# A recurrence with block-diagonal transition matrices and its decay sums on VectorE

**Profile.** How to read it: one execution, slowest core, us unless ns; L and a number is a source line. 1 busy time by engine, 2 the same in 40 slices (tenths; PEclk the granted TensorE clock), 3 DMA queues, 4 the chain that set the end, 5 groups by cost and what they waited for, 6 DMA issues and landing times. The chain is left out here.

```text
span 3902.1 us, 72125 instructions
## 1 busy us (share of the span) xinstructions
PE 3513.0 (90%) x30760; PEld 2119.7 (54%) x30760; DVE 1870.9 (48%) x3213; ACT 682.0 (17%) x1244; POOL 1139.1 (29%) x1734
## 2 busy tenths in 40 slices
PE   6999999999999789999999999989877777777776
PEld 3456666666666546666688888476332323333322
DVE  1334544544544448887840000055465565555645
ACT  2223223223223112122120000011110110100101
POOL 2044334335335301001000000024444444444443
PEclk9999999999999989999999999999999999999999
DMA  9323222222222247776654344459999999999998
GB/s 377 119 69 80 58 72 71 67 72 67 71 72 64 51 159 247 224 251 211 219 186 167 144 158 173 161 222 423 397 427 428 427 427 427 427 428 428 427 427 362
DMA packets 473537, 906.04 MB, mean 232 GB/s; under 512 B 85197, under 2 KB 307106, under 8 KB 404130
## 3 DMA queue, kind: packets, MB, share of 16 engines
q0 software_dynamic: 73728, 536.90, 32.7%
q1 hardware_dynamic: 307808, 318.46, 24.8%
q10 hardware_dynamic: 91714, 46.43, 4.1%
HBM read 889.04 MB, written 12.68 MB: 231 GB/s over the span
## 5 line engine op out<-in xcount | busy, mean ns | idle before, releaser
L2695 PE MATMUL ps<-w_slots,diag 128*128 128x512 f32 x1920 | 899.9, 616 | 250.2 <-DMA w_slots<-in_peer_v,ixv 216.5
L2695 PEld LDWEIGHTS ps<-w_slots,diag 128*128 128x128 f32 x1920 | 358.2, 195 | 789.8 <-issue 458.6
L1006 PE MATMUL ps<-hT,w_slots 128*128 128x512 f32 (+1 forms) x1536 | 619.8, 537 | 4.2 <-PEq L231 2.2
L1696 PE MATMUL ps<-hT,w_slots 128*128 128x256 f32 (+1 forms) x1504 | 497.6, 487 | 6.9 <-PEq L667 4.9
L2202 POOL DMA_INDIRECT w_slots<-in_peer_v,ixv x244 | 268.0, 1098 | 599.7 <-PE ps L2695 510.2
L2433 DVE SCALAR_TENSOR_TENSOR junk<-w_slots,hT 128x2048 f32<-128x2048 f32 x128 | 293.5, 2293 | 269.5 <-DMA w_slots<-in_peer_u,ixu 268.9
L2433 DVE SCALAR_TENSOR_TENSOR junk<-ybT,hT 128x2048 f32<-128x2048 f32 x128 | 293.4, 2292 | 250.9 <-DMA ybT<-in_peer_u,ixu 250.4
L1696 PEld LDWEIGHTS ps<-hT,w_slots 128*128 128x128 f32 x1504 | 284.2, 191 | 180.3 <-issue 159.3
L1006 PEld LDWEIGHTS ps<-hT,w_slots 128*128 128x128 f32 x1536 | 271.3, 190 | 173.7 <-issue 149.1
L736 POOL TENSOR_TENSOR Ypart<-Ym,Sm 128x126 f32<-128x126 f32 (+22 forms) x496 | 186.6, 376 | 484.8 <-DMA Sm<-s_blocks 447.2
L880 DVE SCALAR_TENSOR_TENSOR w_slots<-ps,em,w_slots 128x64 f32<-128x64 f32 x448 | 106.5, 279 | 305.6 <-PE ps L1075 305.6
(11 more groups left out here) (428 smaller groups left out, 4361.7 us busy)
## 6 DMA issues: line engine op xcount, KB each, us to landing
w_slots<-in_w_mod SPq DMA_DIRECT2D x128, 512.0 KB, 5.7
w_slots<-in_w_in SPq DMA_DIRECT2D x56, 1024.0 KB, 6.2
w_slots<-in_w_in ACTq DMA_DIRECT2D x44, 1024.0 KB, 7.5
w_mod_ring<-in_w_mod SPq DMA_DIRECT2D x16, 2048.0 KB, 11.9
w_slots<-in_w_in SPq DMA_DIRECT2D x7, 4096.0 KB, 12.6
w_slots<-in_w_branch_a SPq DMA_DIRECT2D x4, 4096.0 KB, 12.6
w_slots<-in_w_branch_b SPq DMA_DIRECT2D x4, 4096.0 KB, 12.9
w_slots<-in_w_out SPq DMA_DIRECT2D x4, 4096.0 KB, 12.6
```

What stands on the lines that cost most here:

```text
L1006: last = mm(ps[:, 4, t0:TOK], w[m % 2][:, k, :], hT[:, k, t0:TOK], start=(k == 0), stop=(k == KC - 1))
L1696: last = mm(out, w[m % SLOTS_W][:, k, :], hT[:, k, t0:TOK], start=(k == 0), stop=(k == KC - 1))
L2695: last = nc.tensor.matmul(ps[:, 4 * n + c, :], diag[:, k % 2, :], vb[k % NB][:, c * 512:(c + 1) * 512], start=False, stop=False)
```

**Starting point.**

| what | before |
|---|---|
| the profiled execution: its span beside the times of the runs | 3902.1 us; 3905.81, 3908.92, 3910.05 us (no time of its own is given for it) |
| TensorE busy in the span | 3513.0 us (90%) |
| VectorE busy in the span | 1870.9 us (48%) |
| ScalarE, GpSimd busy in the span | 682.0 us, 1139.1 us |
| a turn of the recurrence, from one `bonus` product (L1296) to the next | 782.42 to 856.24 us, 73.8 us |
| projection passes of 128x512 in a row (L1006) | four in 1.98 us, eight in 3.70 us: 0.43 us each |
| passes of 128x128 in a row (L1034) | four in 0.61 us, eight in 1.05 us: 0.11 us each |
| the two shifts of `k_s` on VectorE (L863, L868) | 0.84 and 0.82 us |
| copying 128x16 and 128x512 to `e_in` on ScalarE (L775, L776) | 0.20 and 0.59 us |

**Reference program.**

```python
def wkv7_scan(s0, r, decay, k, v, kk, kka, reverse):
    def step(state, inp):
        r_t, w_t, k_t, v_t, kk_t, kka_t = inp
        sa = jnp.einsum('bhvk,bhk->bhv', state, kk_t)
        state = state * w_t[:, :, None, :] - sa[..., None] * kka_t[:, :, None, :] + v_t[..., None] * k_t[:, :, None, :]
        return state, jnp.einsum('bhvk,bhk->bhv', state, r_t)
    ...
        w_log = -jax.nn.softplus(-(w0[d].astype(f32) + jnp.tanh(wd) @ w2[d].astype(f32))) - 0.5
        ...
        return heads(jnp.exp(-jnp.exp(w_log))), heads(a), heads(k_dir)
```

**Modification.** The transition matrices of two heads, which stood above each other in `Mt`, become the diagonal blocks of a 128x128 matrix whose other blocks are cleared once. A chain step is then one 128x128 by 128x64 product for each direction. The upper block is filled by VectorE as before (with the unit matrix added); the lower one is copied by ScalarE (`me`), and VectorE adds the unit matrix at the end of the turn (`mi`). The sums within chunks leave TensorE: VectorE makes them in place by five additions at distances 1, 2, 4, 8, 16 and one centring operation for each direction, placed between chain steps 9 and 14. The decay logits come in the layout channel by token, so that `decay_logit` is one product instead of four. The order of the exponentials changes, and the second works in place.

```diff
-        Mt, Ct = (held(n).rearrange("p (r t) -> p r t", r=4) for n in (4, 5))
+        Mt = flat_slots[:, 5 * KC * P:7 * KC * P].rearrange("p (r g c) -> p r g c", r=4, g=8)
+        Ct = held(5).rearrange("p (r t) -> p r t", r=4)
...
+                nc.gpsimd.memset(Mt[:, :, :, :], 0.0).then_inc(cleared, 1)
+                pool.wait_ge(cleared, 1)
...
                 def exps(d, p):
-                    act.wait_ge(*PA.by(f"cs{d}", p))
-                    need(act, GA, f"rr{d}", p - 1)
-                    need(act, VA, "em2", p - 1)
-                    edge = chunked(ps[:, 7, :])[:, :, (CH - 1) * (1 - d):(CH - 1) * (1 - d) + 1]
+                    act.wait_ge(*VA.by(f"cs{d}", p))
+                    edge = e_at(d)[:, :, (CH - 1) * (1 - d):(CH - 1) * (1 - d) + 1]
+                    nc.scalar.activation(chunked(eng[:, d, :]), e_at(d), ACT.Exp, scale=-DECAY).then_inc(*AA.did(f"n{d}"))
                     nc.scalar.activation(e_in[:, d, :, d * CH:d * CH + 1], edge, ACT.Exp, scale=-DECAY).then_inc(*AA.did(f"b{d}"))
-                    nc.scalar.activation(e_at(d), chunked(ps[:, 7, :]), ACT.Exp, scale=DECAY).then_inc(*AA.did(f"i{d}"))
-                    nc.scalar.activation(eng[:, d, :], ps[:, 7, :], ACT.Exp, scale=-DECAY).then_inc(*AA.did(f"n{d}"))
+                    act.wait_ge(*AA.by(f"b{d}", p))
+                    nc.scalar.activation(e_at(d), e_at(d), ACT.Exp, scale=DECAY).then_inc(*AA.did(f"i{d}"))
...
+                        act.wait_ge(*PB.by("m", i))
+                        copy(Mt[head(1), :, :, head(1)], groups(ps[head(1), 0:4, :]), AB_.did("me"))
...
+                def running(d, p, *steps):
+                    x = chunked(eng[:, d, :])
+                    for n in steps:
+                        name, span = ("ra", "rb", "rc", "rd", "re")[n], 1 << n
+                        dve.wait_ge(*(VA.by(f"r{'abcd'[n - 1]}{d}", p) if n else AA.by(f"sg{d}", p)))
+                        tt(x[:, :, 0:CH - span], x[:, :, 0:CH - span], x[:, :, span:CH], ALU.add).then_inc(*VA.did(f"{name}{d}"))
+
+                def centred(d, p):
+                    x, whole = chunked(eng[:, d, :]), chunked(eng[:, d, :])[:, :, 0:1]
+                    dve.wait_ge(*VA.by(f"re{d}", p))
+                    need(dve, GA, f"rr{d}", p - 1)
+                    if d == 0:
+                        nc.vector.tensor_scalar(e_at(d)[:, :, CH - 1:CH], whole, 0.5, None, ALU.mult).then_inc(*VA.did(f"rf{d}"))
+                        stt(e_at(d)[:, :, 0:CH - 1], whole.broadcast_to([P, NC, CH - 1]), 0.5, x[:, :, 1:CH], ALU.mult, ALU.subtract).then_inc(*VA.did(f"cs{d}"))
...
                     for j in range(4, NC - 2):
                         chain(j, z)
+                        if A and j in (9, 10):
+                            running(0, p, *((0, 1), (2, 3))[j - 9])
+                        if A and j == 11:
+                            running(0, p, 4)
+                            centred(0, p)
+                        if A and j in (12, 13):
+                            running(1, p, *((0, 1), (2, 3))[j - 12])
                     if A:
+                        running(1, p, 4)
+                        centred(1, p)
                         shift(0, p, 0, k_s[:, :])
                     chain(NC - 2, z)
...
                         dve.wait_ge(*PB.by("m", i))
-                        tt(Mt[:, :, :].rearrange("p r (g k) -> p (r g) k", k=HEAD), ps[:, 0:4, :].rearrange("p r (g k) -> p (r g) k", k=HEAD),
-                           id64[:, :].unsqueeze(1).broadcast_to([P, 32, HEAD]), ALU.add).then_inc(*VB.did("me"))
+                        tt(Mt[head(0), :, :, head(0)], groups(ps[head(0), 0:4, :]), unit_block(0), ALU.add).then_inc(*VB.did("me"))
...
+                        dve.wait_ge(*AB_.by("me", i))
+                        tt(Mt[head(1), :, :, head(1)], Mt[head(1), :, :, head(1)], unit_block(1), ALU.add).then_inc(*VB.did("mi"))
...
-                    for n in range(NT):
-                        last = mm(ps[:, 7, n * P:(n + 1) * P], tanh_w[:, d, n * P:(n + 1) * P], lw2[:, d, :], start=True, stop=True)
-                    last.then_inc(*PA.did(f"u{d}"))
+                    mm(ps[:, 7, :], lw2[:, d, :], tanh_w[:, d, :], start=True, stop=True).then_inc(*PA.did(f"u{d}"))
...
-                def sums(d, p):
-                    pe.wait_ge(*AA.by(("rate1", "n0")[d], p))
-                    for n in range(NT):
-                        last = mm(ps[:, 7, n * P:(n + 1) * P], eng[:, d, n * P:(n + 1) * P], tri[:, d, 0, :], start=True, stop=True)
-                    last.then_inc(*PA.did(f"cs{d}"))
...
                     if j == 1:
-                        pe.wait_ge(*VB.by("ce", z))
+                        pe.wait_ge(*VB.by("mi", z))
...
-                        for h in range(2):
-                            hs = head(h)
-                            m = Mt[hs, c % 4, (4 * d + c // 4) * HEAD:(4 * d + c // 4 + 1) * HEAD]
-                            last = mm(ps[hs, 6, d * HEAD:(d + 1) * HEAD], m, state(d, before(d, c))[hs, :], start=True, stop=True)
+                        last = mm(ps[:, 6, d * HEAD:(d + 1) * HEAD], Mt[:, c % 4, 4 * d + c // 4, :], state(d, before(d, c)), start=True, stop=True)
...
                     chain(14, z)
-                    if A:
-                        sums(0, p)
                     if Z:
                         outputs(0, z, i)
                     piece("r", 0, 4)
...
                         mm(ps[:, 5, :], head_ones[:, :], rn[:, :], start=True, stop=True).then_inc(*PA.did("kss"))
-                        sums(1, p)
```

More of the change, by code:

```diff
@@ L141, in hybrid_block @@
         head_mean = sb("head_mean", [P, P])
-        tri = sb("tri", [P, 2, 2, P])
         below = sb("below", [P, 2, 2, P])
@@ L158, in hybrid_block @@
         mg_pe, mg_w, mg_first = Marks(sem("mg_pe"), "ga gb A B"), [sem("mg_w0"), sem("mg_w1")], [sem(f"mg_first{c}") for c in range(4)]
-        rwkv(nc, sb, sem, ps, a, rows, tiles, ident, ones, head_ones, head_mean, tri, below, par, col, silu_c, modT, hT, ya_out, ya_dram,
+        rwkv(nc, sb, sem, ps, a, rows, tiles, ident, ones, head_ones, head_mean, below, par, col, silu_c, modT, hT, ya_out, ya_dram,
              flat_slots, w_tiles, ss_pe, dt_w, dt_proj, ss_loads)
@@ L171, with front @@
 PP = ["k_k", "k_a", "om_ka", "r_k", "ln_w", "ln_b"]
-def front(nc, sb, sem, ps, a, rows, tiles, ident, ones, head_ones, head_mean, tri, below, par, col, silu_c, modT, hT,
+def front(nc, sb, sem, ps, a, rows, tiles, ident, ones, head_ones, head_mean, below, par, col, silu_c, modT, hT,
           per_pair, shifts, tanh_w, low_a, gate_g, masks, first_weights, flat_slots):
@@ L192, in front @@
         ssq, rstd, half, gain = t("in_ssq", P, NT), t("in_rstd", P, NT), t("minus_half", P, 1), t("in_gain", P, KC, 2)
-        blocks = t("blocks", P, P)
         MUS = RW_COLS // P
@@ L294, in _ @@
                     const(nc.gpsimd.memset(m[HEAD:P, HEAD:P], v))
-                const(nc.gpsimd.memset(tri[:, :, :, :], 0.5))
                 const(nc.gpsimd.memset(below[:, :, :, :], 1.0))
                 for d, sign in ((0, 1), (1, -1)):
-                    for e, base in ((0, 0), (1, -1)):
-                        sel(tri[:, d, e, :], ALU.is_ge, -0.5, base, -sign, [[sign, P]])
                     for e, base in ((0, -1), (1, 0)):
@@ L305, in _ @@
                 const(nc.gpsimd.memset(ln_eps[:, :], LN_X_EPS))
[L306 to L312, removed]
                 const(nc.gpsimd.memset(unit[:, :, :], 0.0))
@@ L559, in need, with rwkv @@
         engine.wait_ge(*marks.by(name, pair))
-def rwkv(nc, sb, sem, ps, a, rows, tiles, ident, ones, head_ones, head_mean, tri, below, par, col, silu_c, modT, hT, ya_out, ya_dram,
+def rwkv(nc, sb, sem, ps, a, rows, tiles, ident, ones, head_ones, head_mean, below, par, col, silu_c, modT, hT, ya_out, ya_dram,
          flat_slots, w, ss_pe, dt_w, dt_proj, ss_loads):
@@ L614, in first_weights @@
             weights(sp, 0, 1)
-        front(nc, sb, sem, ps, a, rows, tiles, ident, ones, head_ones, head_mean, tri, below, par, col, silu_c, modT, hT,
+        front(nc, sb, sem, ps, a, rows, tiles, ident, ones, head_ones, head_mean, below, par, col, silu_c, modT, hT,
               per_pair, shifts, tanh_w, low_a, gate_g, (pad, em, ln_eps, strict, incl, unit, id64), first_weights, flat_slots)
@@ L632, in rwkv @@
         s_out, s_in, y_out, y_in, solve = (sem(x) for x in ("rw_s_out", "rw_s_in", "rw_y_out", "rw_y_in", "rw_solve"))
-        Mt, Ct = (held(n).rearrange("p (r t) -> p r t", r=4) for n in (4, 5))
+        Mt = flat_slots[:, 5 * KC * P:7 * KC * P].rearrange("p (r g c) -> p r g c", r=4, g=8)
+        Ct = held(5).rearrange("p (r t) -> p r t", r=4)
+        cleared = sem("rw_mt_cleared")
         Zt = t("Zt", P, 2, SEQ)
@@ L647, in rwkv @@
         chunked = lambda m: m.rearrange("p (c t) -> p c t", t=CH)
+        groups = lambda m: m.rearrange("p r (g k) -> p r g k", k=HEAD)
         state = lambda d, c: Ct[:, c % 4, (4 * d + c // 4) * HEAD:(4 * d + c // 4 + 1) * HEAD]
```

(31 more changed lines are left out.)

**Effect.** Run time went up by 1.1%.

The changed kernel takes 3952.36 us, the median of four runs (3944.89 to 3955.12); the kernel before takes 3908.86 us, now the median of four. The ratio is 1.0111, with a 95% interval of 1.0097 to 1.0125. The change costs 43.5 us. Forecast were 3884 us, with a range of 3850 to 3908.

What follows compares the result with a forecast made beforehand. TensorE was taken to bound the recurrence: 3.5 us saved minus 1.9 us of new waiting gives 1.6 us in each of 15 or 16 turns, 25 us in all, hence 3884 us, range 3850 to 3908.

Steps and rivals of the forecast that it cites:

- TensorE bounds the recurrence: Recurrence: TensorE busy for 1043 of 1080 us at the full clock, VectorE for 530, so work leaving TensorE shortens a turn.
- a turn 1.6 us shorter: Net per turn: 3.5 us saved on TensorE minus 1.9 us of waiting, in 15 or 16 turns, 25 us.
- New waits were looked for on VectorE alone: VectorE between steps 9 and 13: idle 1.82 us each time, so two shortened additions fit; later work delays step 14.
- 3.5 us a turn leave TensorE: TensorE's savings per turn: sums 2.0 us, decay logits perhaps 0.1 us, chain 1.4 us.
- A chain step falls from 0.58 to 0.44 us: TensorE's chain: four full passes of 0.11 us, saving 0.14 us at some 10 of 14 steps, 1.4 us a turn.
- The wait in front of the outputs is 1.9 us a turn: Behind step 13, VectorE's additions, centring and shifts delay step 14 to near 818.7; TensorE waits, giving back 1.9 us.
- The clock was taken as given: Recurrence: TensorE's busy time was read at the full clock; the forecast has no term for a clock change.
- The slower side, about 3945 us: Chain: full-size weight loads for 64 columns cost 0.19 us a pass, a step 0.76 us, adding 40 us; slower's chance 0.12.
- The unit addition at the end of the turn: VectorE at the turn's end: about 2.2 us, finished before the first chain step needs it.

**Why the prediction was wrong.**

**The main cause.** The decay sums on VectorE are additions with both inputs in SBUF, and they run while GpSimd solves its triangular systems. A GpSimd operation of 0.4 us that begins beside one takes 0.7 us. The solve, a chain of 62 dependent operations, went from 28.7 to 32.0 us a turn, and TensorE had only about 1.6 us of room before it needed the result. So the solved blocks hold it up by 3.3 - 1.6 = 1.7 us a turn, and by that much the part of the turn from the transposed blocks (GpSimd's input) to the first product with the solved ones grew, from 46.0 to 47.7 us, although 3.2 us of TensorE's work had left it. The whole turn went from 74.2 to 77.3 us. Ten additions without any use, placed in VectorE's idle time in a kernel that keeps its sums on TensorE, show the cause: they raised the solve from 28.7 to 32.3 us and the time from 3897.7 to 3959.2 us. Turning the sums into one-input operations of the same extents (which leaves the sums out) brought the changed kernel from 3952.4 to 3923.5 us.

A second delay of nearly the same length lay over it. TensorE's own way through that part is, as an estimate, 42.7 us of work, 2.0 us of waiting for VectorE and 2.2 us for the half clock behind it, together 46.9 of the 47.7 us. So had only the solve been as short as before, that part would still have been longer than its 46.0 us of before. The other 1.4 us of the longer turn lie behind the first use of the solved blocks and are only partly explained; see the end of this section.

Point by point:

- *TensorE bounds the recurrence, so what leaves it shortens a turn as long as nothing new makes it wait.* This is the step that failed. TensorE was busy 97% of the time, but a second chain ran beside it with nearly the same length: transposed blocks, a transfer, the solve, a transfer back. In the kernel before TensorE used the result 0.6 to 3.4 us after VectorE had begun to transpose it, 2.1 us in the mean, where the shortest way takes 0.55. The room of about 1.6 us was never read off. Had it been, 3.5 us of savings could have been worth, as an estimate, 1.6 at most, even with a solve of the old length. The forecast was a turn 1.6 us shorter; it got 3.1 us longer.
- *New waits were looked for on VectorE alone.* The forecast asked whether the additions fit into VectorE's gaps. They do, two between each pair of chain steps, with 0.3 to 0.6 us left. It didn't ask what they do to GpSimd, and put that at nothing. The price could be read from the trace of before: beside a shift of `k_s` with two inputs in SBUF a GpSimd operation of 110 elements took 0.72 us, and otherwise 0.39. In the turn that has no next pair, and so none of these operations beside the solve, the solve took 27.2 us and not 28.7. The Trainium skill has the rule, in "SBUF — State Buffer", section "Who interferes with whom": a VectorE instruction with two SBUF inputs contends with a GpSimd instruction that reads SBUF. This case's trace agrees, with 0.68 us for a 110-wide operation beside an addition and 0.43 beside a one-input operation.
- *3.5 us a turn leave TensorE.* Nearly right: 3.2 us, from 45.9 to 42.7 us of work between the transposed blocks and the use of the solved ones, measured at nearly full clock with the chain step moved ahead of the shifts.
- *A chain step falls from 0.58 to 0.44 us.* Right: 0.46. TensorE's tile shape stays the same from the projections through the step and back. The Trainium skill says in "TensorEngine Tiling (Array Packing)", section "Key Properties", that changing the tiling mode drains TensorE; the trace is in line with it, as the step between full-size neighbours got 0.12 us shorter, but no run shows the drain by itself: a step also has four passes now instead of eight. With the chain alone the kernel took 3897.7 us, 8.7 less than before, less than half of what 1.4 us a turn promised. The part of the turn that holds the chain did get 1.4 us shorter; the part behind it got 0.5 us longer, 0.2 of that by waits for the filling of the matrices in six of fourteen turns.
- *The wait in front of the outputs is 1.9 us a turn.* Its size is right: 1.96. Its worth is not. Moving the chain step ahead of the shifts cut it to 0.6 us and made the kernel slower, 3962.7 us, because TensorE then waited 3.8 us a turn for the solved blocks. With the faster solve of the one-input operations the same move cost nothing: 3915.3 us against 3923.5, a difference that the scatter of the runs doesn't clear.
- *The clock was taken as given.* Before, it stood at 1.00 through the turns. Behind the wait of 2 us it fell to 0.50, 1.2 GHz, in twelve of fourteen turns, and passes that took 1.99 us took 3.34. As an estimate the half clock cost about 2.6 us a turn in the changed kernel (the length of each part of the turn times what its mean clock lacks to 1, 47.7 x 0.047 + 29.7 x 0.011), most of it in the part where TensorE would otherwise have waited for GpSimd anyway. So two bounds met: GpSimd's result and a TensorE held up by VectorE and the clock come at nearly the same moment, and TensorE waited for the solved blocks in 8 of 14 turns only.
- *The slower side, about 3945 us, was seen in full-size weight loads of 0.19 us a pass.* A step would have taken 0.76 us; it took 0.46, so that price wasn't paid. The slower kernel came from the sums: with them on VectorE and the old chain it took 3943.7 us. That the measured times lie near the 3945 us of that rival is chance.
- *The unit addition at the end of the turn is done before the first chain step needs it.* Right: TensorE shows no wait for VectorE at that step.

What stays open: the stretch from the first use of the solved blocks to the next transposed ones grew by 1.4 us, from 28.3 to 29.7. About 0.3 us of that is the half clock. With the chain alone it grew by 0.5 us, with the sums alone by 1.0, and with one-input operations and the chain step moved it was 29.9 us, so late blocks are not its only reason. Idle times of up to 1.6 us in the middle of runs of small products, for which the trace names no releaser, come at irregular places in every kernel, and somewhat more in the changed one (23 us of them in fourteen turns, 13 before). They are about 0.7 us of it, and no run isolated them. That the half clock makes the move of the chain step a loss, rather than a gain of nothing, is read from the granted clock of that stretch (0.93); no run could take the clock's fall away by itself.

**What to carry to other kernels.**

When the busiest engine is relieved, look for the second chain first: find where it waits for another engine's result and how long that result has been lying there. That room is all that can be gained, and here it was 1.6 us against 3.5. Work moved to an engine "with idle time" is not free if its operations hold up those of an engine on that second chain: look in the trace for operations of the same size that take unlike times, and see what ran beside them; prefer forms with one SBUF input, or a time when the other rests. And don't value a wait by its length: take it away, and see which one is behind it.

**What the runs showed of the hardware.**

- A GpSimd `tensor_tensor` of 110 elements took 0.38 to 0.39 us with no VectorE operation beside it, 0.68 us beside a two-input addition of VectorE and 0.43 beside a `tensor_scalar` of the same extents. Beside the chain's operations, which read one of their inputs from PSUM, it took 0.39.
- The GpSimd operation waits for the end of VectorE's. Over the 232 operations of fifteen solves in the changed kernel that began while VectorE ran an operation with two inputs in SBUF, they ended 0.28 us after it in the mean, and as long after it where 0.2 to 0.3 us of it had been left (23 operations) as where more than 0.6 us had (5 operations). One that had begun before the addition kept its length: 0.43 us for 115 elements at 832.46 us.
- VectorE gives way less: the five additions of a direction took 2.94 us in the first turn, where GpSimd was at rest, and 3.2 to 3.3 us in the mean beside the solve.
- A gap of 2.0 us in TensorE's work, in a stretch that was otherwise full, was followed by half clock for 3 to 7 us in twelve of fourteen turns. Gaps of 1.4 to 1.7 us, with the one-input operations, were in seven of fourteen; gaps of 0.57 us, with the chain step moved ahead of the shifts, in none of fourteen.
